# Gated linear attention: decay, scan and exponentials placed inside the attention loop, the convolution norm beside the output products

**Profile.** The page is one execution under the profiler, slowest core; times in us unless marked ns, Lnnn a source line. Parts: engine busy times, 40 slices in busy tenths (PEclk is TensorE's granted clock), DMA queues, the critical chain, the costliest instruction groups (busy, mean ns, idle before and its releaser), DMA issues.

```text
span 4558.4 us, 50026 instructions
## 1 busy us (share of the span) xinstructions
PE 2964.4 (65%) x17354; PEld 1289.0 (28%) x17354; DVE 2789.8 (61%) x6337; ACT 954.6 (21%) x2379; POOL 2699.0 (59%) x2760
## 2 busy tenths in 40 slices
PE   6997855566655565666578968455556665555555
PEld 4565521122211221222134655111212122212111
DVE  3515457667676677667535363676667766766673
ACT  2134012212221222122121331122122212211221
POOL 3700027777777777777748000577777777777775
PEclk9998678777788877877789968788878778888878
DMA  6532239999999999999931102799999999999998
GB/s 217 182 113 94 84 141 409 409 409 407 404 408 404 405 406 406 406 405 403 403 128 35 38 3 83 298 409 408 409 404 403 406 402 409 402 408 406 405 405 349
DMA packets 471181, 1450.20 MB, mean 318 GB/s; under 512 B 54165, under 2 KB 131345, under 8 KB 470801
## 3 DMA queue, kind: packets, MB, share of 16 engines
q0 software_dynamic: 368640, 1342.34, 74.4%
q1 hardware_dynamic: 102290, 104.66, 7.1%
HBM read 1443.62 MB, written 3.21 MB: 317 GB/s over the span
## 4 chain that ended last, share of the span: by engine, by line
PE 26%; DMA 23%; DVE 22%; POOL 15%; issue 11%; DVEq 2%; ACT 1%; SPq 0%; ACTq 0%; POOLq 0%
PE ps L551 25%; DMA arena<-in_peer_u,expert_rows 13%; DVE arena L1454 9%; DMA arena<-in_peer_v,expert_rows 9%; POOL arena L526 7%; POOL arena L534 7%; PE ps L686 1%; DVE arena L1402 1%; DVE arena L1371 1%; DVE top_indices L1401 1%; DVE arena L1433 1%; DVE arena L1436 1%; DVE chosen_pair L1438 1%; DVE top_values L1404 1%; DVE best_positions L1401 1%
## 5 line engine op out<-in xcount | busy, mean ns | idle before, releaser
L551 PE MATMUL ps<-arena 64*64 64x512 f32 (+5 forms) x14768 | 2740.3, 679 | 1430.7 <-issue 1175.7
L1454 DVE CUSTOM_DVE_ANT_0 arena<-arena,ps 128x1024 f32<-128x1024 f32 x1280 | 1526.7, 1219 | 891.3 <-DMA arena<-in_peer_u,expert_rows 887.9
L551 PEld LDWEIGHTS ps<-arena 64*64 64x64 f32 (+2 forms) x14768 | 1136.7, 179 | 3018.4 <-issue 2904.8
L526 POOL DMA_INDIRECT arena<-in_peer_u,expert_rows x1280 | 1217.9, 952 | 686.0 <-issue 306.7
L534 POOL DMA_INDIRECT arena<-in_peer_v,expert_rows x1280 | 1211.0, 946 | 412.2 <-issue 358.2
L1184 ACT ACTIVATE arena<-constants,expert_weight 128x64 f32<-128x64 f32 x1280 | 380.3, 339 | 1402.5 <-PE ps L551 1378.5
L513 POOL MEMSET arena<- 128x5632 f32 x2 | 9.6, 4792 | 372.8 <-ACTq L257 372.8
L1299 DVE TENSOR_REDUCE score_max<-ps 128x1 f32<-128x640 f32 (+1 forms) x80 | 57.4, 718 | 246.8 <-PE ps L551 246.8
L506 POOL TENSOR_SCALAR arena<-arena,vec_columns 128x512 f32<-128x512 f32 x120 | 150.4, 1264 | 10.2 <-issue 10.2
L515 POOL MEMSET arena<- 128x2048 f32 x2 | 3.6, 1806 | 226.7 <-DVEq L257 226.7
L1111 ACT ACTIVATE arena<-ps 128x256 f32<-128x256 f32 x80 | 30.7, 384 | 457.8 <-PE ps L551 444.2
(11 more groups left out here) (162 smaller groups left out, 1819.2 us busy)
## 6 DMA issues: line engine op xcount, KB each, us to landing
arena<-in_ada_w SPq DMA_DIRECT2D x40, 1024.0 KB
arena<-in_peer_u,expert_rows POOLq DMA_INDIRECT x1280
arena<-in_peer_v,expert_rows POOLq DMA_INDIRECT x1280
arena<-in_w_in SPq DMA_DIRECT2D x32, 512.0 KB, 4.1
arena<-in_ada_w SPq DMA_DIRECT2D x4, 2048.0 KB, 18.7
arena<-in_w_out SPq DMA_DIRECT2D x4, 2048.0 KB, 7.6
arena<-in_peer_wq SPq DMA_DIRECT2D x2, 4096.0 KB, 18.7
peer_modulation<-modulation_rows SPq DMA_DIRECT2D x4, 1536.0 KB, 11.5
```

The source lines that it names most:

```text
L526: pool.indirect_dma_start(UR[:, k % RING, :], None, u_rows, bass.IndirectOffsetOnAxis(ap=rows[:, g % LIVE, k:k + 1], axis=0))\
L551: return pe.matmul(out, lhsT, rhs, start=start, stop=stop)
L1454: dve.tensor_tensor_reduce(out=UR[:, k % RING, :], in0=UR[:, k % RING, :], in1=pair(1), scale=1.0, scalar=0.0, op0=ALU.mult, op1=ALU.add, ...
```

**Old kernel.**

| What | Value |
|---|---|
| Time, median of three runs | 4559.03 us (4555.75 to 4562.23) |
| Profiled execution, its own time | 4560.16 us |
| Span of its trace | 4558.4 us |
| Busy: TensorE, VectorE, ScalarE, GpSimd | 65%, 61%, 21%, 59% |
| Last attention steps to first state update, layers 1 and 2 | 416 to 461 us, 2652 to 2697 us: TensorE busy 16.2 and 16.0 of 45 us, granted clock 0.58 in both |
| Attention of layer 2, 2550 to 2600 us | TensorE busy 49.3 of 50 us, VectorE 23.5, ScalarE 25.3; granted clock 1.00 |
| Barrier behind attention, layer 1 | about 421.2 us |
| Convolution reciprocals | 4.15 us each, two per layer |
| Rounds of masked products | 4.12 us apart; VectorE idle some 3.36 us before each |

**Reference program.**

```python
def gla_chunk_scan(q, k, v, log_a, s0):          # chunks of 64 tokens
    bc = jnp.cumsum(chunks(log_a), axis=-2)
    def step(state, inp):
        qi, ki, vi, bi = inp
        q_dec = qi * jnp.exp(bi)
        k_dec = ki * jnp.exp(-bi)
        a = jnp.where(lower, jnp.einsum('bhid,bhjd->bhij', q_dec, k_dec), 0.0)
        o = jnp.einsum('bhij,bhje->bhie', a, vi) + jnp.einsum('bhid,bhde->bhie', q_dec, state)
        b_last = bi[:, :, -1, :]
        state = state * jnp.exp(b_last)[..., None] + jnp.einsum(
            'bhjd,bhje->bhde', ki * jnp.exp(b_last[:, :, None, :] - bi), vi)
        return state, o
...
def trunk_layer(x, cvec, p, l, ctx):
...
    la_f = jax.nn.log_sigmoid((gaf @ p['gla_a_w_f'][l] + p['gla_a_b_f'][l]).astype(jnp.float32)) / GLA_NORMALIZER
...
    u = jax.nn.silu(group_layer_norm(u, p['conv_norm_g'][l], p['conv_norm_b'][l]))
...
    mix = jnp.concatenate([o_gla, u, o_att], axis=-1) @ p['w_out'][l]
    x = x + gate1 * mix
```

**Change tried.** During attention, ScalarE takes the logarithm at step 16; VectorE makes the decay and scan of part j at step 17 + 4j; ScalarE takes the three exponentials of that part at step 19 + 4j; VectorE multiplies them with q and k at step 22 + 4j. After the barrier the key transposes come first, mixed with the means and variances of the convolution norm; its reciprocals and scalings move behind rounds 3 and 7 of the masked products. The state products use four PSUM buffers instead of eight, buffers move in the arena so that they are free during attention, and the modulation chunks of the first layer come every third step of attention instead of every fourth.

```diff
@@ -156,17 +156,17 @@
         OTOK = at(20992, 512)
         LZ = at3(21504, 4, NTOK)
 
-        ST = A[:, 12544:18176].rearrange("p (i s e) -> p i s e", i=4, s=11)
+        ST = [A[:, i:i + 1408].rearrange("p (s e) -> p s e", s=11) for i in (16384, 17792, 19200, 27904)]
         LA = at3(0, 4, NTOK)
-        KK = at3(20736, 4, NTOK)
-        QD = at3(18176, 4, NTOK)
-        KD = at3(23296, 4, NTOK)
+        KK = LZ
+        QD = at3(12800, 4, NTOK)
+        KD = [at(i, NTOK) for i in (26624, 27264, 31744, 32384)]
         KKT = A[:, 35064:37624].rearrange("p (i t f) -> p i t f", i=4, t=NT)
-        ATM = A[:, 31744:32768].rearrange("p (r h d i) -> p r h d i", r=2, h=2, d=2)
-        OG = at3(20736, 2, NTOK)
-        OSQ = at3(22016, 2, NTOK)
-        OSD = at3(25856, 2, NTOK)
-        CSQ = at3(25856, 2, NTOK)
+        ATM = A[:, 25472:26496].rearrange("p (r h d i) -> p r h d i", r=2, h=2, d=2)
+        OG = at3(21504, 2, NTOK)
+        OSQ = at3(22784, 2, NTOK)
+        OSD = at3(24064, 2, NTOK)
+        CSQ = at3(2560, 2, NTOK)
...
@@ -285,8 +285,12 @@
 
         def in_attention(i):
 
-            n = IN_PROJECT + (i - 2) // 4
-            return n if i >= 2 and i % 4 == 2 and n < NC else None
+            n = IN_PROJECT + (i - 2) // 3
+            return n if i >= 2 and i % 3 == 2 and n < NC else None
+
+        def part_at(i, first):
+
+            return (i - first) // 4 if first <= i < first + 16 and (i - first) % 4 == 0 else None
...
@@ -510,7 +514,8 @@
                 pool.drain().then_inc(S["conv_done"], 1)
                 phase_end(pool, PH * l + 1)
                 pool.wait_ge(S["out_done"], 16 * (N_OUT * l + 2))
-                pool.memset(ST[:, :, :, :], 0.0).then_inc(S["st_zero"], 1)
+                pool.memset(at(16384, 3 * 1408), 0.0).then_inc(S["st_zero"], 1)
+                pool.memset(ST[3], 0.0).then_inc(S["st_zero"], 1)
                 phase_end(pool, PH * l + 2)
                 pool.memset(KEYS[:, :, :], 0.0).then_inc(S["keys_zero"], 1)
...
@@ -771,25 +776,30 @@
 
             def gla(l):
 
-                for ct in range(2):
-                    wide(pair(ct), mean_mat, CX[:, ct, :]).then_inc(S["cx_mean"], 1)
-                for ct in range(2):
-                    pe.wait_ge(S["cx_sq"], 2 * l + ct + 1)
-                    wide(zp(ct), mean_mat, CSQ[:, ct, :]).then_inc(S["cx_var"], 1)
-                for i in range(4):
-                    if i < 2:
-                        pe.wait_ge(S["cx_sd"], 2 * l + i + 1)
-                    pe.wait_ge(S["qk_ready"], 4 * l + i + 1)
+                def kk_transposes(i):
                     for t in range(NT):
                         m = pe.transpose(zp(i)[:, P * t:P * t + P], KK[:, i, P * t:P * t + P], ident)
                     m.then_inc(S["kk_ps"], 1)
+
+                for i in range(2):
+                    kk_transposes(i)
+                for ct in range(2):
+                    wide(pair(ct), mean_mat, CX[:, ct, :]).then_inc(S["cx_mean"], 1)
+                for i in range(2, 4):
+                    pe.wait_ge(S["cx_cent"], 2 * l + i - 1)
+                    kk_transposes(i)
+                for ct in range(2):
+                    pe.wait_ge(S["cx_sq"], 2 * l + ct + 1)
+                    pe.wait_ge(S["kk_ready"], 4 * l + ct + 1)
+                    wide(zp(ct), mean_mat, CSQ[:, ct, :]).then_inc(S["cx_var"], 1)
                 pe.wait_ge(S["kk_ready"], 4 * l + 4)
                 for u, (i, ch, _n) in enumerate(UPD):
-                    if u >= 8:
-                        pe.wait_ge(S["st_ready"], NUPD * l + u - 7)
+                    if u >= 4:
+                        pe.wait_ge(S["st_ready"], NUPD * l + u - 3)
                     q = slice(64 * (ch % 2), 64 * (ch % 2) + 64)
-                    mm(PS[:, u % 8, 0:P], KKT[q, i, ch // 2, :],
+                    mm(PS[:, u % 4, 0:P], KKT[q, i, ch // 2, :],
                        VT[q, ch // 2, P * (i % 2):P * (i % 2) + P]).then_inc(S["dS_ps"], 1)
+                pe.wait_ge(S["cx_sd"], 2 * (l + 1))
                 pe.wait_ge(S["st_ready"], NUPD * (l + 1))
                 for s in range(2 * NT):
                     hp, t = s // NT, s % NT
@@ -800,7 +810,7 @@
                         q = slice(64 * hb, 64 * hb + 64)
                         for dr in range(2):
                             i = 2 * dr + hp
-                            m = mm(PS[:, 4 + 2 * (s % 2) + hb, P * dr:P * dr + P], KD[q, i, cols], QD[q, i, cols])
+                            m = mm(PS[:, 4 + 2 * (s % 2) + hb, P * dr:P * dr + P], KD[i][q, cols], QD[q, i, cols])
                     m.then_inc(S["a_ps"], 1)
                     if s >= 1:
                         gla_out(l, s - 1)
@@ -1052,8 +1062,17 @@
                         st.link(act.activation(LZ[:, i - 8, :], LA[:, i - 8, :], ACT.Abs))
                     if 12 <= i < 16:
                         st.link(act.activation(LZ[:, i - 12, :], LZ[:, i - 12, :], ACT.Exp, scale=-1.0))
-                    if i == NS + 2:
+                    if i == 16:
                         act.activation(LZ[:, :, :], LZ[:, :, :], ACT.Ln, bias=1.0).then_inc(S["ln_done"], 1)
+                    j = part_at(i, 19)
+                    if j is not None:
+                        act.wait_ge(S["b_ready"], 4 * l + j + 1)
+                        act.activation(QD[:, j, :], LA[:, j, :], ACT.Exp, scale=1 / 16)
+                        act.activation(KD[j], LA[:, j, :], ACT.Exp, scale=-1 / 16)
+                        act.activation(KK[:, j, :], KK[:, j, :], ACT.Exp, scale=1 / 16).then_inc(S["ex_done"], 1)
+                        if j == 3:
+                            act.activation(e_last[:, :, :], e_last[:, :, :], ACT.Exp, scale=1 / 16)\
+                                .then_inc(S["el_ready"], 1)
                     if i < NS:
                         softmax(i)
                     if i < 2:
@@ -1066,24 +1085,23 @@
                         mod_rows(7, in_attention(i))
 
             def gla(l):
+                def keys_out(i):
+                    act.wait_ge(S["kk_ps"], 4 * l + i + 1)
+                    act.activation(KKT[:, i, :, :], zp(i)[:, 0:NTOK].rearrange("p (t f) -> p t f", t=NT), ACT.Copy)\
+                        .then_inc(S["kk_ready"], 1)
+
+                act.wait_ge(S["mod_out"], 64 * stored(NC))
+                for i in range(2):
+                    keys_out(i)
                 for ct in range(2):
                     act.wait_ge(S["cx_cent"], 2 * l + ct + 1)
                     act.activation(CSQ[:, ct, :], CX[:, ct, :], ACT.Square).then_inc(S["cx_sq"], 1)
+                for i in range(2, 4):
+                    keys_out(i)
                 for ct in range(2):
                     act.wait_ge(S["cx_var"], 2 * l + ct + 1)
                     act.activation(CSQ[:, ct, :], zp(ct)[:, 0:NTOK], ACT.Sqrt, bias=eps_c[:, 0:1])\
                         .then_inc(S["cx_sd"], 1)
-                for i in range(4):
-                    act.wait_ge(S["b_ready"], 4 * l + i + 1)
-                    act.activation(QD[:, i, :], LA[:, i, :], ACT.Exp, scale=1 / 16)
-                    act.activation(KD[:, i, :], LA[:, i, :], ACT.Exp, scale=-1 / 16)
-                    act.activation(KK[:, i, :], KK[:, i, :], ACT.Exp, scale=1 / 16).then_inc(S["ex_done"], 1)
-                act.activation(e_last[:, :, :], e_last[:, :, :], ACT.Exp, scale=1 / 16).then_inc(S["el_ready"], 1)
-                act.wait_ge(S["mod_out"], 64 * stored(NC))
-                for i in range(4):
-                    act.wait_ge(S["kk_ps"], 4 * l + i + 1)
-                    act.activation(KKT[:, i, :, :], zp(i)[:, 0:NTOK].rearrange("p (t f) -> p t f", t=NT), ACT.Copy)\
-                        .then_inc(S["kk_ready"], 1)
                 for ct in range(2):
                     act.wait_ge(S["cx_ready"], 2 * l + ct + 1)
                     act.activation(MIX[:, 2 + ct, :], CX[:, ct, :], ACT.Silu, bias=vec[:, R_CNB + ct:R_CNB + ct + 1])
@@ -1315,25 +1333,11 @@
                     tt(OTOK.rearrange("p (h e) -> p h e", h=8), PS[:, 6, :].rearrange("p (h e) -> p h e", h=8),
                        prec[:, :].unsqueeze(2).to_broadcast([P, 8, 64]), ALU.mult).then_inc(S["o_ready"], 1)
 
-                for i in range(NS + 3):
-                    if i < NS:
-                        maxima(i)
-                    if 2 <= i < NS + 2 and i % 2:
-                        evacuate(i - 2)
-                    if i >= 10 and i % 8 == 2:
-                        normalise((i - 10) // 8)
-
-            def gla(l):
-
-                for i in range(4):
-                    dve.wait_ge(S["ln_done"], l + 1)
-                    st.do(stt(LA[:, i, :], LA[:, i, :], 0.0, LZ[:, i, :], ALU.min, ALU.subtract))
-                st.after(st.n)
-                for ct in range(2):
-                    dve.wait_ge(S["cx_mean"], 2 * l + ct + 1)
-                    tt(CX[:, ct, :], CX[:, ct, :], pair(ct)[:, 0:NTOK], ALU.subtract).then_inc(S["cx_cent"], 1)
-                for i in range(4):
-
```

(55 more changed lines are left out.)

**After the run.** New time over old: 1.0094, so slower.

The changed kernel takes 4603.39 us (median of four runs, 4595.63 to 4606.66) against 4560.36 us before (four runs): ratio 1.0094, 95% interval 1.0081 to 1.0107. It is slower by 43 us, where 24.5 us less was forecast, and lies outside the range.

What follows compares the result with a forecast made beforehand. TensorE was taken to bound attention, a VectorE and ScalarE chain the stage behind it. Saving 2 x 26.5 us less 28.5 us of attention delays gave 24.5 us less: 4534 us, between 4515 and 4553.

Steps and rivals of the forecast that it cites:

- What bounds the attention loop: Attention loop: TensorE sets the 3.04 us step; VectorE's copy ends 1.18 us before the transposes that need it.
- The saving behind the barrier: Stage behind attention: shortening the VectorE and ScalarE chain brings the first update at 13 to 14 us, saving 26.5 us per layer.
- The two 4.15 us reciprocals between the mask products: Behind the barrier: they go where VectorE waits 3.4 us for each 4.1 us round; updates and output loop keep their length.
- The delays in attention: Attention loop: four decays cost 12 us, logarithm 2.5, products 0.6 now and then; about 15.5 us second layer, 13 first.
- the sum: Whole kernel: 2 x 26.5 us saved less 28.5 us of attention delays is 24.5 us, giving 4534 us.
- the strongest way to the slower side: Attention: TensorE gaps lower its clock, twenty 3 us steps per layer lengthen by half, 60 us, 4594 us; slower: chance 0.06.

**Why the prediction was wrong.**

The main cause of the slowdown: the moved work leaves TensorE idle for a few us inside the attention loop, and at such a stall its granted clock falls from 1.00 to 0.50 (from 2.4 to 1.2 GHz). In layer 2 one stall of 2.54 us, from the logarithm, does it, and the clock doesn't come back before the barrier. In layer 1 it falls at the same stall, comes back under a modulation chunk, and falls for good at a decay's stall of 2.80 us. Steps of 3.03 us become steps of 5.71 us; attention grows by 44.7 us in layer 1 and 50.9 us in layer 2, and the 28.4 us per layer that are saved behind the barrier don't pay for it. With discarded products on TensorE in these stalls, everything else as in the change, the kernel took 4538.1 us instead of 4603.4; with the same work cut into pieces that leave no long stall, 4508.6 us.

- **What bounds the attention loop: right.** TensorE sets its 3.04 us steps, and work on VectorE and ScalarE costs only where it makes TensorE wait: with the moved work in pieces VectorE was busy up to 17.5 of 20 us, and layer 2's loop was only 4.1 us longer than before the change.
- **The saving behind the barrier: right.** Forecast 26.5 us per layer, measured 28.3 and 28.5. The first state update came 11.5 us behind the barrier, where 13 to 14 were expected. The two 4.15 us reciprocals between the mask products cost nothing: in layer 1 the stretch from the first update to the next barrier took 78.4 us before and after.
- **The delays in attention: right for layer 2 and short for layer 1, at the speed that they were worked out for.** The waits that decays, logarithm and products put into TensorE's steps were forecast at 15.5 us in layer 2 and 13 in layer 1. With discarded products that keep the clock at 1.00, layer 2's attention was 16.1 us longer than before the change, layer 1's 20.7. The stalls themselves measured 2.54 us (logarithm; forecast 2.5) and 2.80 us (decay; about 3). One was overlooked in layer 1: the chunk of step 20, put there by the new spacing, waited 2.41 us for ScalarE.
- **The step that failed: the sum left TensorE's speed alone.** It added the stalls to steps of 3.04 us each, as if the steps behind a stall kept their length; they took 5.71 us. That made 24.5 us less; the kernel with the clock kept up by discarded products took 22.3 us less (4538.1 against 4560.4), so the sum was that of a kernel whose clock holds. That the two are so close is in part luck: the saving was 3.8 us larger than forecast and the delays 8.3 us larger. The fall of the clock was named as the strongest way to the slower side, with 4594 us and twenty steps in each layer at one and a half times their length; being slower got a chance of 0.06. The mechanism is what happened (4603), the nearness of the number again in part luck: some twenty steps of layer 2 nearly doubled, in layer 1 the clock was down for good only in the last 79 us, and at the lower speed the later decays held TensorE up by no more than 0.57 us each, so that most of their forecast delay fell away.
- **A sign that was there.** The trace before held a reason for a higher chance of the fall: in the last steps of attention, where TensorE waits between small products, its mean clock was already 0.85 in layer 1 and 0.81 in layer 2 (windows view of the kernel before; the last three numbers are granted clock, DMA share, GB/s):

```profile
400.00:421.00 21.00, 17.76 (x108) 14.21 (x107) 8.91 (x28) 11.30 (x30) 0.00 (x0) 0.85 0.07 27
2640.00:2657.00 17.00, 13.86 (x84) 11.09 (x82) 6.80 (x24) 9.50 (x25) 0.00 (x0) 0.81 0.00 0
```

- **What shows that the stall does it and not the work.** In the kernel before, the logarithm alone moved to step 16, with no decay in the loop, made one stall of 2.54 us and lengthened layer 2's attention from 122.2 to 171.5 us. In the other direction, discarded products in the stalls of the changed kernel took that attention from 173.1 to 138.3 us with all of the moved work left where it was, and all of the work in pieces made it 126.4 us long, with VectorE busy 17.5 of 20 us and the clock at 1.00 up to the last 12 us.
- **What stays open.** Two versions that only changed the order (copies ahead of the decays; the logarithm behind the copy) gave 4576.9 and 4606.8 us, because each left one stall in layer 2 (1.66 and 4.70 us), and the clock fell at it. A stall's length alone doesn't settle whether the clock falls: in layer 1 of the changed kernel it fell at 2.54 and 2.80 us and held at the 2.41 us ahead of the chunk. What does settle it wasn't tried, nor was why the clock returns under the modulation chunks of layer 1 and not under the attention steps of layer 2. The new spacing of the chunks, which makes the stall of 2.41 us and leaves no chunk behind the decay's, wasn't run by itself.

**What to carry to other kernels.**

Where TensorE bounds a loop, a wait of a few us put into it is not priced by its own length: look up whether the granted clock holds behind it, and price the case, too, in which every step up to the next stage runs at the lower speed. Moved work goes in pieces behind whatever the next product waits for, so that the slack of each step takes it; here the same instructions made layer 2's attention 50.9 us or 4.1 us longer by their place alone. If pieces can't be had, a discarded product in the gap can be cheaper than the gap: here discarded products in both layers took 65 us off the changed kernel.

**What the runs showed of the hardware.**

Two things were not expected. In the attention loop the clock fell at single stalls as short as 1.54 and 1.66 us (layers 1 and 2 of the kernel with the copies ahead of the decays; in layer 2 the clock was 0.50 from 2600 us on), while stalls of 1.34 us in the run with discarded products left it at 1.00. No limit by length follows from that: the changed kernel's 2.41 us stall in layer 1 left the clock at 1.00 as well. And once down it stayed down in layer 2 for 111 us of attention steps in which TensorE is recorded busy for 108; in layer 1 it was back at 1.00 after a modulation chunk. The Trainium skill, page "TensorE: Matmul & The Clock Gate", section "What's actually happening", says that the throttled half rate is the default and that activity releases it. The traces here agree on the two speeds (1.00 and 0.50) and on a fall at idle stretches, if not at every one; a release is seen in layer 1 (0.87, then 1.00), and none in layer 2 up to the barrier, with TensorE recorded busy.
